# One fused two-layer step on one core: conditioning weights in buffers of their own, norms by tile, and another order of banks around the V stage

## The diff under test

Each of the four `w_ada` slices gets a buffer of its own (`ada_slot`) and a semaphore of its own. In layer 2 slices 0 and 1 are loaded at blocks 104 and 116 of V, slice 2 and the bias after the last block's weights are split, slice 3 after the last block is accumulated. At the start, the loads are issued in the order slice 0, constants, bias, slices 1 to 3, the tiles of X, the vectors, the first `w_in` slice; the first product waits for slice 0, the constants and the bias.
The first and the last block of V go through the tiles in the order 3, 4, 1, 2 (`LAST_ORDER`), so that the four `vbank` banks come first; VectorE reads those four first, and the conditioning products wait for these four reads only. ScalarE squares each tile for the next norm as it becomes final.
In the output projection's second half each tile goes through its norm by itself, its transposes stand between the projection's tiles, and the first halves of queries 0 and 1 stand ahead of the last tile's transposes. Some areas move for this: `HTF` and `HTL` change places. The wait for the spill of X stands before `HTL` is written, where it stood before the modulation.
ScalarE rounds the first two V blocks and the first weighted hidden block (`value_high`, `weighed_high`) beside the last two blocks of U; V's first tile in `sbank` waits for ScalarE by itself.

The diff, cut to its core (left out are changes of addresses that only follow from these, and declarations):

```diff
 ARENA = 44904
-A_HTL = A_P
+A_HTF, A_HTL, A_XTMP = A_P, A_X, 27928
 A_WQ, A_QT, A_SC = 19736, 27928, 29464
 A_UR, A_UH, A_UL, A_GE = 19736, 23832, A_MIX, A_ROWS + 2048
 A_ZERO = A_MIX - ZERO
...
 A_HB = (0, 512, 1024, 27928)
-A_GG, A_TMP = A_X, A_X + 4096
-A_XB, A_ACC, A_VG, A_OUT = A_HT, 14616, 15640, 15640
-A_VR, A_VH, A_VL, A_HWH, A_HWL = 28440, 32536, 36632, 40728, 42776
+A_GG, A_TMP = A_P, A_P + 4096
+A_XB, A_ACC, A_VG, A_OUT = A_HT, A_X, A_X + 1024, A_P
+A_VR, A_VH, A_VL = 28440, 32536, 36632
+A_HWH, A_HWL = (43880, 40728, 41240, 41752), (44392, 42264, 42776, 43288)
 WSLOT = 4096
+A_ADA = (19736, 23832, 28136, 32232)
+TILES_FINAL = (0, 3, 4, 1, 2)
+LAST_ORDER = (2, 3, 0, 1)


...

-        wslot = [AR[:, A_WR + i * WSLOT:A_WR + (i + 1) * WSLOT] for i in range(3)]
+        out_slot = [AR[:, A_WR + i * WSLOT:A_WR + (i + 1) * WSLOT] for i in (1, 2)]
+        ada_slot = [AR[:, a:a + WSLOT] for a in A_ADA]
         PR = AR[:, A_P:A_P + NT * IN_COLS].rearrange("p (t c) -> p t c", t=NT)
...
         VH, VL = rounded("VH", [4, D], A_VH), rounded("VL", [4, D], A_VL)
-        HWH, HWL = rounded("HWH", [4, ND], A_HWH), rounded("HWL", [4, ND], A_HWL)
+        HWH, HWL = ([rounded(f"{n}{i}", [ND], a)[:, :] for i, a in enumerate(at)] for n, at in (("HWH", A_HWH), ("HWL", A_HWL)))
...
         setup_in = sem("setup_in")
         vectors_in = sem("vectors_in")
-        slice_in = [sem(f"slice_in{i}") for i in range(3)]
+        slice_in = [sem(f"slice_in{i}") for i in range(2)]
+        ada_in = [sem(f"ada_in{i}") for i in range(4)]
+        bias_in = sem("bias_in")
+        gain_in = sem("gain_in")
+        x_in = [sem(f"x_in{i}") for i in range(NT)]
+        x_new = sem("x_new")
         cond_in = sem("cond_in")
...
-
-            def slice_done(w):
-                slice_read.append((w.filled.sem, w.filled.n))
+                return out_slot[i]
+
+            def transposed_tile(t):
+                xn_t.next(pe)
+                for half, W in enumerate((S, V)):
+                    ps = W.open(pe)
+                    for j in range(4):
+                        k = 4 * half + j
+                        ins = pe.transpose(ps[:, j * P:(j + 1) * P], MIX[:, t, k * P:(k + 1) * P], ident)
+                    W.close(ins)

             def transposed_norm():
                 for t in range(NT):
-                    xn_t.next(pe)
-                    for half, W in enumerate((S, V)):
-                        ps = W.open(pe)
-                        for j in range(4):
-                            k = 4 * half + j
-                            ins = pe.transpose(ps[:, j * P:(j + 1) * P], MIX[:, t, k * P:(k + 1) * P], ident)
-                        W.close(ins)
+                    transposed_tile(t)
                 for W in (S, V):
                     W.landed(pe)
...
@@ -565,14 +575,15 @@
             for layer in range(DEPTH):

                 if layer:
-                    pe.wait_ge(acc_read, 8 * layer)
+                    pe.wait_ge(acc_read, 8 * layer - 4)
                 for n in range(ADA_FIRST):
-                    w = next_slice().rearrange("p (k n) -> p k n", k=KD)
+                    pe.wait_ge(ada_in[n], 16 * (layer + 1))
                     if n == 0:
-                        pe.wait_ge(vectors_in, 64 * (layer + 1))
-                        pe.wait_ge(setup_in, 16 * 3)
+                        pe.wait_ge(bias_in, 16 * (layer + 1))
+                        pe.wait_ge(setup_in, 16)
+                    w = ada_slot[n].rearrange("p (k n) -> p k n", k=KD)
                     V.close(conditioned(V.open(pe), w, bada[:, n * 512:(n + 1) * 512]))
-                    slice_done(V)
+                ada_read.append(V.filled.n)
                 ada_t.next(pe)

                 ps = V.open(pe)
...
+                if layer:
+                    pe.wait_ge(acc_read, 8 * layer)
...
-                transposed_norm()
+                    if t >= 1:
+                        transposed_tile(t - 1)
+                for W in (S, V):
+                    W.landed(pe)
                 wq_read.append([])


                 pe.wait_ge(subkeys_in, 16 * (layer + 1))
                 w = None

-                def query(c, w):
+                def query(c, w, halves=(0, 1)):
                     hi, lo = WQH[c // 4 % 2][:, c % 4], WQL[c // 4 % 2][:, c % 4]
-                    for j in range(2):
+                    for j in halves:
...
                             if c >= 4:
                                 ws_t.next(pe)
-                        after = query(c, w)
+                        if c == 0:
+                            query(0, w, (0,))
+                            query(1, w, (0,))
+                            transposed_tile(NT - 1)
+                            for W in (S, V):
+                                W.landed(pe)
+                        after = query(c, w, (0, 1) if c >= 2 else (1,))
                         if c % 4 == 3:
                             wq_read[-1].append(S.filled.n)
...
                 banks = sbank + vbank

                 def output_block(b, first=False, last=False):
                     vs_t.next(pe)
                     low_t.next(pe)
-                    for t in range(NT - 1):
+                    for t in LAST_ORDER if first or last else range(NT - 1):
+                        if first and t == 0:
+                            S.landed(pe)
                         rows = slice(t * P, (t + 1) * P)
                         for ch in range(2):
-                            pe.matmul(banks[2 * t + ch][:, :], HWH[:, b, rows], VH[:, b, ch * 512:(ch + 1) * 512],
+                            pe.matmul(banks[2 * t + ch][:, :], HWH[b][:, rows], VH[:, b, ch * 512:(ch + 1) * 512],
                                       start=first, stop=False)
                         for ch in range(2):
-                            pe.matmul(banks[2 * t + ch][:, :], HWH[:, b, rows], VL[:, b, ch * 512:(ch + 1) * 512],
+                            pe.matmul(banks[2 * t + ch][:, :], HWH[b][:, rows], VL[:, b, ch * 512:(ch + 1) * 512],
                                       start=False, stop=False)
                         for ch in range(2):
-                            ins = pe.matmul(banks[2 * t + ch][:, :], HWL[:, b, rows], VH[:, b, ch * 512:(ch + 1) * 512],
+                            ins = pe.matmul(banks[2 * t + ch][:, :], HWL[b][:, rows], VH[:, b, ch * 512:(ch + 1) * 512],
...
                     V.give(ins)

-            v.wait_ge(setup_in, 16 * 3)
+            v.wait_ge(setup_in, 16)
             v.tensor_reduce(sel32, ident.rearrange("p (j c) -> p c j", c=32), AX_X, ALU.add).then_inc(sel_ready, 1)
...
                     V.give(v.tensor_copy(ada[:, n * 512:(n + 1) * 512], ps[:, :]))
                 v.drain().then_inc(ada_rows, 1)
+                v.wait_ge(gain_in, 16 * (layer + 1))
                 modulation(0)
                 normed()
                 modulated(HTk, 0)
                 v.drain().then_inc(it_half, 1)
+                v.wait_ge(vectors_in, 32 * (layer + 1))

...
@@ -1447,16 +1469,22 @@
                         V.give(tt(tmp, ps[:, :], GB[:, 0, cond_of(t), n * 512:(n + 1) * 512], ALU.mult))
                         v.drain()
                         ins = tt(X[:, t, n * 512:(n + 1) * 512], X[:, t, n * 512:(n + 1) * 512], tmp, ALU.add)
+                        job += 1
                         if n == 1:
                             ins.then_inc(x_tile, 1)
-                        job += 1
-                v.drain().then_inc(x_ready, 1)
-                normed()
-                v.drain()
+                            v.drain()
+                            if t == NT - 1:
+                                v.drain().then_inc(x_ready, 1)
+                            rt_t.next(v)
+                            v.reciprocal(rinv[:, t:t + 1], root[:, t:t + 1])
+                            v.drain()
+                            v.tensor_scalar(MIX[:, t, :], X[:, t, :], rinv[:, t:t + 1], None, ALU.mult).then_inc(xn_ready, 1)
+                            if t >= 1:
+                                modulated(HTF, 1, (t - 1,))
+                modulated(HTF, 1, (NT - 1,))
+                v.drain().then_inc(half_ready, 1)
+
                 v.wait_ge(x_spilled, 16 * (2 * layer + 2))
-                modulated(HTF, 1)
-                v.drain().then_inc(half_ready, 1)
-
                 ht_t.next(v)
                 tt(HTL[:, :, :], HTF, HTH[:, :, :].bitcast(F32), ALU.subtract).then_inc(split_ready, 1)
                 for n in range(1, 4):
...
                 tt(ACC, ACC, GB[:, 1, 0, :], ALU.mult)
                 v.drain()
-                tt(X[:, 0, :], XB[:, 0, :], ACC, ALU.add)
+                tt(X[:, 0, :], XB[:, 0, :], ACC, ALU.add).then_inc(x_new, 1)
                 banks = sbank + vbank
-                for i, ps in enumerate(banks):
+                for i in (4, 5, 6, 7, 0, 1, 2, 3):
+                    ps = banks[i]
                     t, cols = 1 + i // 2, slice((i % 2) * 512, (i % 2 + 1) * 512)
```

(195 more changed lines are left out.)

3 lines of the change are left out of this document (removed).

## What the kernel has to compute

```python
sh_a, sc_a, g_a, sh_f, sc_f, g_f = split(silu(cond) @ w_ada + b_ada, 6)   # cond differs for prompt and sample
h = rms_norm(x, gain[0]) * (1 + sc_a) + sh_a
parts = h @ w_in + b_in                       # 2576 columns, for three mixers
mix = concat(mlstm(parts), windowed_attention(parts), diff_attention(parts)) @ w_out
x = x + g_a * mix
h = rms_norm(x, gain[1]) * (1 + sc_f) + sh_f
q = h @ wq                                    # 8 heads x 2 x 128
s = q . subkeys                               # 128 keys each side; top 16 x top 16 -> top 16 experts per head
x = x + g_f * sum_k gelu(U[e_k] . h) * gate_k * V[e_k]     # 16384 experts
```

## The kernel as it stood

| | |
|---|---|
| time, median of 2 runs | 4693.3 us (4693.21 to 4693.39) |
| the profiled execution: time | 4671.8 us |
| its span, mean granted TensorE clock | 4670.0 us, 0.962 |
| PE busy | 4489.1 us (96%) |
| DVE busy | 2732.4 us (59%) |
| ACT busy | 1339.7 us (29%) |
| POOL busy | 1674.5 us (36%) |
| chain that ended last, by engine | PE 91%, DVE 3%, DMA 3%, ACT 1%, DVEq 1%, issue 1% |
| moved by DMA | 823.60 MB, mean 176 GB/s |

### Its profile

The page is one execution under the profiler, slowest core; times in us unless marked ns, Lnnn a source line. Parts: engine busy times, 40 slices in busy tenths (PEclk is TensorE's granted clock), DMA queues, the critical chain, the costliest instruction groups (busy, mean ns, idle before and its releaser), DMA issues.

```text
span 4670.0 us, 62126 instructions
## 1 busy us (share of the span) xinstructions
PE 4489.1 (96%) x22750; PEld 3669.3 (79%) x22750; DVE 2732.4 (59%) x7299; ACT 1339.7 (29%) x2178; POOL 1674.5 (36%) x1543
## 2 busy tenths in 40 slices
PE   6999999999999999999979998999999999999998
PEld 4866588888888888888758664988888888888887
DVE  2865326999511167777638653179995112677776
ACT  2253132222222222222222522222222222222222
POOL 0000000577777377222100000006777774762221
PEclk9978899999999999999989779999999999999999
DMA  5184313333333488888641743133333334888885
GB/s 195 44 296 146 126 37 108 125 120 129 123 124 121 147 309 294 302 291 297 209 155 62 274 146 126 37 121 120 124 125 124 127 120 163 312 296 296 294 290 198
DMA packets 356032, 823.60 MB, mean 176 GB/s; under 512 B 67430, under 2 KB 119174, under 8 KB 349830
## 3 DMA queue, kind: packets, MB, share of 16 engines
q1 hardware_dynamic: 222728, 602.65, 37.2%
q0 software_dynamic: 77824, 134.97, 8.4%
q10 hardware_dynamic: 55296, 83.91, 4.9%
HBM read 655.67 MB, written 165.68 MB: 176 GB/s over the span
## 4 chain that ended last, share of the span: by engine, by line
PE 91%; DVE 3%; DMA 3%; ACT 1%; DVEq 1%; issue 1%; SPq 0%; ACTq 0%
PE sbank L528 10%; PE sbank L527 10%; PE sbank L526 10%; PE sbank L946 5%; PE sbank L949 5%; PE sbank L952 5%; PE vbank L946 5%; PE vbank L952 5%; PE vbank L949 5%; PE vbank L856 3%; PE sbank L535 3%; PE sbank L537 3%; PE sbank L536 3%; DVE AR L992 2%; PE sbank L894 2%; PE vbank L680 1%
## 5 line engine op out<-in xcount | busy, mean ns | idle before, releaser
L1945 POOL DMA_INDIRECT gates<-AR x1024 | 1081.7, 1056 | 1986.0 <-DVEq L1600 1596.5
L528 PE MATMUL sbank<-HTH,UL 128*128 128x512 f32 x2048 | 814.1, 398 | 0.0
L526 PE MATMUL sbank<-HTH,UH 128*128 128x512 f32 x2048 | 799.1, 390 | 13.5 <-DVE UL L992 13.5
L527 PE MATMUL sbank<-HTL,UH 128*128 128x512 f32 x2048 | 803.8, 392 | 0.0
L992 DVE TENSOR_TENSOR UL<-AR,UH 128x1024 fp32r<-128x1024 f32 x256 | 307.7, 1219 | 660.2 <-ACT UH L1699 659.3
L1958 POOL DMA_INDIRECT AR<-in_v,AR x256 | 313.2, 1223 | 670.0 <-DVE AR L1475 631.3
L1908 ACT ACTIVATE VH<-AR 128x1024 fp32r<-128x1024 f32 x256 | 271.1, 1060 | 962.7 <-PE vbank L952 961.9
L526 PEld LDWEIGHTS sbank<-HTH,UH 128*128 128x128 f32 x2048 | 385.9, 188 | 93.5 <-issue 13.9
L527 PEld LDWEIGHTS sbank<-HTL,UH 128*128 128x128 f32 x2048 | 385.5, 188 | 91.0
L528 PEld LDWEIGHTS sbank<-HTH,UL 128*128 128x128 f32 x2048 | 385.2, 188 | 83.8
L1706 ACT ACTIVATE AR<-sbank 128x512 f32<-128x512 f32 x256 | 153.4, 599 | 1008.5 <-PE sbank L528 1008.4
(11 more groups left out here) (252 smaller groups left out, 7937.8 us busy)
## 6 DMA issues: line engine op xcount, KB each, us to landing
AR<-in_u SPq DMA_DIRECT2D x256, 512.0 KB, 3.7
AR<-in_v SPq DMA_DIRECT2D x256, 512.0 KB, 4.5
gates<-AR SPq DMA_DIRECT2D x32, 2048.0 KB, 19.2
hidden<-AR ACTq DMA_DIRECT2D x256, 256.0 KB, 2.5
AR<-gates SPq DMA_DIRECT2D x64, 1024.0 KB, 8.7
AR<-hidden SPq DMA_DIRECT2D x256, 256.0 KB, 5.9
AR<-in_w_ada SPq DMA_DIRECT2D x32, 1024.0 KB
AR<-in_w_in SPq DMA_DIRECT2D x14, 1472.0 KB, 6.3
```

Of the source, the lines that this page charges most:

```text
L526: pe.matmul(ps[:, :], UH[:, b, k, :], HTH[:, k, P:N], start=(k == 0), stop=False)
L527: pe.matmul(ps[:, :], UH[:, b, k, :], HTL[:, k, P:N], start=False, stop=False)
L528: ins = pe.matmul(ps[:, :], UL[:, b, k, :], HTH[:, k, P:N], start=False, stop=(k == KD - 1))
L1945: g.indirect_dma_start(gates_flat.rearrange("(x o) -> x o", o=1), bass.IndirectOffsetOnAxis(ap=slot_of[i][:, c:c + 1], axis=0), gate_of[i] ...
```

## Expected

The prediction took the kernel as bound by TensorE nearly everywhere, busy 96% of the span. It summed 20, 14, 18 and 7 us, and nothing at the end, to 59 us: 4693 - 59 = 4634 us, range 4618 to 4655.

## Timing with the edit

Run time went down by 1.3%.

| | before | changed |
|---|---|---|
| time, median of 2 runs | 4693.3 us | 4611.6 us (4610.7 to 4612.5) |
| ratio, 95% interval | | 0.9869 (0.9831 to 0.9908) |
| the profiled execution: time | 4671.8 us | 4612.5 us |
| its span, mean granted clock | 4670.0 us, 0.962 | 4610.6 us, 0.967 |

By the ratio the kernel is 1.3% faster. The ratio is not that of the two medians, which is 0.9826 and lies just outside the interval. The two timed runs of the kernel before lie 21.5 us above its profiled execution, and above all its later runs, which spread from 4660 to 4689 us with a median of 4672 on each of the two chips of the experiments. The two traces stand 59.4 us apart, and those 59.4 us are what is taken apart here.

A forecast was written before the change was run, and what follows sets the result against it.

The forecast's parts named there:

- The boundary: Between the layers: weights loaded in advance and vbanks closed first leave four bank reads before the conditioning products; 20 us off.
- The start: Kernel start: first product waits for one slice, constants and bias, about 15 us instead of 30.1; 14 us off.
- Output projection to queries: After each output projection: transposes move among its tiles at full clock, about 3 us of waiting remain; 9 us off, twice.
- U to V: Between U and V, where TensorE is idle 4.7 of 6 us: 3.5 us off, twice.
- the very end: Kernel end: no gain, since VectorE's chain of 1.4 us a bank follows the prompt's update, not TensorE.
- The fear that TensorE would lose its clock: Last projection: clock falls to 0.5, some 48 us twice take double, about 4730 us; slower by over 2% 0.03.

## Looking back

### Why the time came out as it did

The main cause of the measured gain is that the products of the conditioning, at the head of each layer, start earlier. Of the 59.4 us between the two traces, 33.6 lie at the boundary between the layers and 20.8 at the start. TensorE was idle there for 24.0 us behind the first V stage and for 30.4 us at the start, and now is for 0.6 and 12.6 us. Two things did this. Before, the first product waited for loads that it doesn't need (rows, gains and state), since one semaphore stood for them and the bias together: at the boundary the first slice of its weights had landed 16 us before it started. Now it waits for its slice, the constants and the bias alone. And at the boundary the weights are loaded in advance, beside V. When only the loads were put behind V again, the boundary took 46.0 us, against 28.2 in the changed kernel and 61.8 before: loading in advance makes 17.9 us of the gain there, and the other 15.8 stay without it. When the order of the banks was put back and all eight reads were waited for, the boundary took 37.8 us; this share of 9.7 us overlaps with the other two. No run put back a part of the start, so its share is read from the traces alone: before, slice 0 and the constants had landed by 17.0 us and the last of the vectors at 30.1; in the changed kernel the constants land at 12.1 us.

Point by point, against what was forecast (4634 us, range 4618 to 4655; the ratio of 0.9869 makes 4631.8 us of the median before, while the median itself, 4611.6, lies below the range; the two timed runs of the kernel before, 4693.3, which the forecast starts from, lie above all that this kernel took later, 4660 to 4689):

- The boundary was forecast at 20 us and gave 33.6. That the wait in front of the products goes was right, but the forecast put it down to loading in advance, where 15.8 us went by the shorter list of loads that the first product waits for. Two terms were off. Five us were counted for VectorE's reads of four banks after V; the reads start when the first bank is complete, 4.3 us before V ends, and run beside the last three tiles, so that 0.6 us stay. And the products were said to stay at 17.9 us of work, which was their length at a granted clock of 0.66; without the idle time before them a slice of the weights takes 2.9 us and not 5.5, and it is 12.2 us from the first product to the columns in place of 20.1. The Trainium skill (TensorE: Matmul & The Clock Gate, section HAM oscillation — how this bites in real kernels) books half of the throttled duration as lost. The trace agrees, as the same products take about half the time at the full clock (2.9 us against 5.5).
- The start was forecast at 14 us and gave 20.8. The first product waits 12.6 us and not 15. The rest of the loads was to give some of that back and didn't: TensorE waits 1.4 us for the fourth slice, where it waited 1.8 before.
- Output projection to queries was forecast at 9 us in each layer and gave 4.4. This step failed in its last term, "about 3 us of waiting remain for the last tile". It is 5.5 us: in ScalarE's and VectorE's order the eviction of the fourth tile's transposes stands behind the square and root, or the scaling, of the fifth tile, and the first query waits for that eviction. The idle time also lowers the clock of the queries (0.82 over 13.7 us). With the evictions placed first the stretch got another 6.1 and 5.1 us shorter, which brings the gain to 10.5 and 9.3 us, the 9 of the forecast.
- U to V, where TensorE was idle for 4.7 us, was forecast at 3.5 us in each layer. The idle time went altogether, and with it the half clock of the first products, 2.5 us more.
- That the very end gives nothing was right (15.2 us both times), but the reason given, that VectorE's reads follow the update of the prompt, was wrong. VectorE waits for TensorE there in both kernels, and reads its first bank 4.3 us before the last product ends; whichever tile is complete first, the eight reads behind it take the same 11 us.
- The forecast had no term for the V loop. It lost 5.8 us in each layer to the address of two small operands: with nothing else changed in the kernel before, their new addresses gave the changed kernel's 21.947 us for a turn of four blocks in place of 21.760, and with adjoining slots again in the changed kernel it went back to 21.760. So the early rounding of the first weighted block, for which they were moved, costs more than it brings: without it the stretch from U to the end of V is 3.2 and 2.1 us shorter.
- Layer 2 lost 7.8 us between input and output projection, most of it in the mixers, at a granted clock of 0.77 in place of 0.80. No part of the change is meant to act there. In eight traces the mixers' stretch took 232 to 254 us with no order among the kernels, so it is taken as the scatter of the runs. What sets its clock in a run was not tried.
- The fear that TensorE would lose its clock while it alternates with transposes did not come true: the output projection, transposes included, takes 75.4 us where it took 72.6 without them, and the granted clock is 1.00 in its second half.

The sum came out close to the forecast (59 us; the traces differ by 59.4) because two terms were too small by 20 us together, with 8 us more from U to V, against 9 us too much at the output projection, 12 us lost in V's loop and 7 in the mixers. A right total here doesn't speak for each of its terms.

### What to carry to other kernels

Look at what the first product behind a wait really waits for: a semaphore shared with loads that it doesn't need cost some 16 us of idle time here. Where a change takes away TensorE's idle time before a short stretch of products, price that stretch too at its length with the full clock. When tiles flow through two engines' in-order queues, put the eviction that the next product needs ahead of the work on the following tile. After any change of a memory map compare the time of one turn of the long loops, as a busy share of 100% at full clock hides a loss: here seven products fewer in 200 us, and 1.3 us less of weight loads, were the sign.

### What the runs showed of the hardware

The start address of TensorE's stationary operand changes the pace of products, at an unchanged granted clock of 1.00. With fp32r products of 128 x 512 columns, each with its own weights, the pace was 226.7 ns a product with `HWH` and `HWL` where the kernel before has them and 233.3 ns with both 64 bytes higher. The first slot alone at 320 or 384 bytes beyond a multiple of 512 from there slowed its own block by 0.16 and 0.15 us and the first products of the next. Whether the absolute address counts, or its place relative to the moving operand (`VH` and `VL` were never moved), was not tried, nor was a slot that lies apart at a start of the fast kind. The Trainium skill asks of an operand's start a multiple of its element's size, and adds "This is about legality, not speed" (SBUF — State Buffer, Operand start alignment); all the addresses here fulfil that rule, and their speeds differ by 2.9%.
